# Half of a group's kernel-matrix transfers moved from SyncE's queue to GpSimd's

### What does this kernel compute?

```python
def _diag_scan(u, a_bar, b_bar, s0, reverse):
    bu = jnp.einsum('blgh,gph->blgp', u.astype(jnp.complex64), b_bar)
    a = jnp.broadcast_to(a_bar, (1, L) + a_bar.shape)
    a_cum, s = lax.associative_scan(_scan_combine, (a, bu), reverse=reverse, axis=1)
    ...
def _readout(s, c_mat):
    return jnp.einsum('blgp,ghp->blgh', s, c_mat).real
...
    y_lat = ((_readout(sl_f, c_mat[0]) + _readout(sl_b, c_mat[1])).reshape(Bn, L, D_SSM)
             + d * u_lat.astype(jnp.float32))
```

### What was edited?

SyncE issues the transfers t = 0..3 of a group and GpSimd t = 4..7, behind the same two waits (`KB` full, and the group that used the buffer before read out). GpSimd's count on semaphores of their own, and TensorE and ScalarE wait for both. GpSimd's loop stands behind the end of its state scan and ahead of its loads of the gates (`SGA`, `SGB`).

```diff
+        mi_loaded_late = [sem(f"mi_loaded_late{i}") for i in range(3)]
...
         def mi_count(l, q):
 
-            return 16 * T * (l * len(range(q % 3, 8, 3)) + q // 3 + 1)
+            return 16 * (T // 2) * (l * len(range(q % 3, 8, 3)) + q // 3 + 1)
...
                     pe.wait_ge(mi_loaded[x], mi_count(l, p))
+                    pe.wait_ge(mi_loaded_late[x], mi_count(l, p))
...
                             act.wait_ge(mi_loaded[x], mi_count(l, q - 3))
+                            act.wait_ge(mi_loaded_late[x], mi_count(l, q - 3))
...
                 pool.nop().then_inc(rec_done, 1)
+                for q in range(8):
+                    x = q % 3
+                    for side in range(2):
+                        banks.released(pool, ("kb", l, q, side))
+                    if q >= 3:
+                        banks.wait(pool, ("y", l, q - 3))
+                    for t in range(T // 2, T):
+                        pool.dma_start(MI[t * H:(t + 1) * H, x, :, :],
+                                       KB[:, x, :, 7 - t:15 - t, :].rearrange("p g t h -> p g (t h)")).then_inc(mi_loaded_late[x], 16)
...
                         banks.wait(sp, ("y", l, q - 3))
-                    for t in range(T):
+                    for t in range(T // 2):
                         sp.dma_start(MI[t * H:(t + 1) * H, x, :, :],
                                      KB[:, x, :, 7 - t:15 - t, :].rearrange("p g t h -> p g (t h)")).then_inc(mi_loaded[x], 16)
```

### Where does the old version spend its time?

The page is one execution under the profiler, slowest core; times in us unless marked ns, Lnnn a source line. Parts: engine busy times, 40 slices in busy tenths (PEclk is TensorE's granted clock), DMA queues, the critical chain, the costliest instruction groups (busy, mean ns, idle before and its releaser), DMA issues.

```text
span 2518.9 us, 29433 instructions
## 1 busy us (share of the span) xinstructions
PE 2128.4 (84%) x10959; PEld 1714.8 (68%) x10959; DVE 1620.5 (64%) x1815; ACT 1160.2 (46%) x1126; POOL 302.1 (12%) x321
## 2 busy tenths in 40 slices
PE   4979866686989999589746769999999999999994
PEld 1657746575777777467535658787878787878783
DVE  3483375255355544655742478888888888888886
ACT  2222241224212222323412347777777777777774
POOL 2025920011100000023930110000000000000000
PEclk9979987797999999789967879999999999999997
DMA  8556201351722222157113549999999999999993
GB/s 265 193 203 205 97 1 43 93 199 52 234 84 79 89 90 94 67 187 255 61 24 117 179 174 385 348 381 340 381 338 387 332 391 337 384 341 378 339 387 120
DMA packets 251783, 544.76 MB, mean 216 GB/s; under 512 B 13896, under 2 KB 66976, under 8 KB 251552
## 3 DMA queue, kind: packets, MB, share of 16 engines
q1 hardware_dynamic: 231968, 487.69, 54.3%
q0 software_dynamic: 8176, 32.25, 4.0%
q10 hardware_dynamic: 11552, 23.64, 2.5%
HBM read 519.38 MB, written 27.30 MB: 217 GB/s over the span
## 4 chain that ended last, share of the span: by engine, by line
PE 66%; DVE 11%; ACT 6%; issue 5%; DMA 5%; POOL 4%; SPq 2%; ACTq 0%; DVEq 0%; POOLq 0%
PE bank L459 57%; ACT split L1029 3%; DMA raw<-in_w_mod 2%; DVE split L1417 2%; PE bank L491 2%; SPq L2245 2%; POOL ssm_state L2121 1%; PE bank L721 1%; PE bank L916 1%; POOL scan_tmp L2117 1%; POOL scan_tmp L2116 1%; DVE block_in_f L1884 1%; POOL scan_tmp L2119 1%; DVE norm_tmp L1584 1%; DVE YA L1841 1%
## 5 line engine op out<-in xcount | busy, mean ns | idle before, releaser
L1417 DVE TENSOR_TENSOR split<-raw,split 128x2048 fp32r<-128x2048 f32 x221 | 511.1, 2322 | 360.0 <-ACT split L1029 359.2
L459 PE MATMUL bank<-split,block_in 128*128 128x512 f32 x2688 | 643.6, 396 | 23.9 <-DVE block_in L1422 16.1
L459 PEld LDWEIGHTS bank<-split,block_in 128*128 128x128 f32 x2688 | 505.7, 190 | 136.3 <-issue 19.9
L1029 ACT ACTIVATE split<-raw 128x2048 fp32r<-128x2048 f32 x221 | 422.4, 1916 | 236.4 <-PE bank L459 224.9
L459 PE MATMUL bank<-HT,split 128*128 128x512 f32 (+1 forms) x1824 | 382.5, 372 | 7.4 <-DVE HT L1422 3.7
L459 PEld LDWEIGHTS bank<-HT,split 128*128 128x128 f32 x1824 | 322.1, 192 | 65.5 <-DVE HT L1422 4.1
L459 PE MATMUL bank<-split,block_hidden 128*128 128x512 f32 x1344 | 314.9, 390 | 0.0
L459 PEld LDWEIGHTS bank<-split,block_hidden 128*128 128x128 f32 x1344 | 251.5, 188 | 52.4
L459 PE MATMUL bank<-split,HT 128*128 128x512 f32 (+1 forms) x816 | 179.6, 383 | 29.9 <-DVE HT L1422 25.0
L459 PEld LDWEIGHTS bank<-split,HT 128*128 128x128 f32 x816 | 148.1, 202 | 63.4 <-DVE HT L1422 26.1
L459 PE MATMUL bank<-split,hidden 128*128 128x512 f32 x528 | 130.8, 407 | 16.1 <-DVE YA L1872 15.3
(11 more groups left out here) (339 smaller groups left out, 2292.6 us busy)
## 6 DMA issues: line engine op xcount, KB each, us to landing
raw<-in_w_exp_up SPq DMA_DIRECT2D x56, 1024.0 KB, 7.9
raw<-in_w_mod SPq DMA_DIRECT2D x48, 1024.0 KB, 6.7
raw<-in_w_exp_down SPq DMA_DIRECT2D x48, 1024.0 KB, 7.2
raw<-in_w_exp_gate SPq DMA_DIRECT2D x40, 1024.0 KB, 7.4
raw<-in_w_in SPq DMA_DIRECT2D x26, 1024.0 KB, 5.3
exp_small<-in_w_exp_gate SPq DMA_DIRECT2D x24, 1024.0 KB, 7.4
exp_tok<-in_w_exp_gate SPq DMA_DIRECT2D x24, 1024.0 KB, 7.6
exp_x<-in_w_exp_up SPq DMA_DIRECT2D x24, 1024.0 KB, 7.5
```

Of the source, the lines that this page charges most:

```text
L459: ins = nc.tensor.matmul(outp, lhs(x, w), rhs(x, w), start=start and j == 0, stop=stop and j == 2)
L1029: nc.scalar.activation(split[:, slot, 0, :], src, ACT.Copy).then_inc(w_round, 1)
L1417: V_.tensor_tensor(split[:, slot, 1, :], src, split[:, slot, 0, :].bitcast(F), ALU.subtract).then_inc(w_split, 1)
```

### How long did it take before?

| | before |
|---|---|
| median of three runs | 2518.6 us |
| profiled execution, and its span | 2520.75 us, 2518.9 us |
| PE busy, DVE busy, ACT busy, POOL busy | 84%, 64%, 46%, 12% |
| mean granted clock of TensorE | 0.915 |
| output stage, layer 0 and layer 1 (first to last transfer issued) | 392.5 to 450.9 us, 1296.3 to 1357.5 us |

### What happened to the run time?

The edit saved 1.1% of the run time.

The changed kernel takes 2493.0 us (median of four runs, 2478.9 to 2498.1) against 2517.6 us before (four runs); the ratio is 0.9893, with a 95% interval of 0.9861 to 0.9926. It is faster by 24.6 us, near the 2497 us forecast and inside the range.

The account below looks back on a forecast made before the run. It took the output stages to be bound by a ring through DMA issue, eight transfers in series from SyncE. Shorter links, 6.9 us, and the end, 4.3 us, gave 22.4 us over two layers; likeliest 2497 us, range 2487 to 2512 us.

Parts of the forecast that it names:

- a link: Output stage, groups 0, 2 and 4: each link falls by 2.3 us from 6.8 us, three giving 6.9 us.
- GpSimd's half would land last: Within a group's link: GpSimd's four land about 4.5 us after the first issue, SyncE's four after 4.2 us.
- the last two groups: End of the output stage, groups 6 and 7: 12.96 us become some 8.6 us, a gain of 4.3 us.
- 11.2 us a layer and 22.4 us in all: Both output stages: three shorter links, 6.9 us, and the end, 4.3 us, in each of two layers.
- no term for TensorE's clock: Read-outs in the output stages: the forecast gave no gain or loss for the clock.
- the gate loads that now queue behind GpSimd's new work: GpSimd's queue after the transfers: needed some 45 us later, so nothing was counted for them.
- Its way to a slower kernel: GpSimd's transfers land after 11.0 us: links of 13.3 us, 52 us lost over both layers, 2571 us; slower had chance 0.08.

Follow-up runs that it names:

- the second split kernel: The changed kernel with 8 products of the identity added on TensorE ahead of the wait for groups 2, 4 and 6; 2481.8 us, ratio 0.9860 against the kernel before.

### Why was the prediction right, and which terms were off?

The main cause of the 24.6 us is what was forecast: in each of the output stage's eight steps (groups), the read-out used to wait for eight transfers issued in series by one engine, 0.64 us apart, on the path that sets the end, and now waits for four in series. The first issue to the last landing fell from 6.80 to 4.51 us for one group of layer 0. Along the chain of the two output stages the waits from VectorE's last piece to the read-out got 20.2 us shorter, and the read-outs on it, by TensorE's clock, 9.5 us; together these are the 29.75 us that the stages gave.

Two runs speak against a second queue as such: with whole groups put on the two queues in turn, as many transfers moved as in the change, the kernel took 2517.8 us, no faster than before (ratio 1.0001); with all eight on GpSimd and none on SyncE, 2512.1 us. In both a landing that the end of layer 0's stage waited for came late, 5.30 or 6.17 us after its issue, so they don't price the end of a stage. With TensorE kept busy ahead of the read-outs by added products of the identity, in both kernels, the split (half of a group's transfers on each queue) still took 21.4 us from the two output stages. That is no price at one clock: granted clocks were 0.95 and 0.94 without the split and 0.89 with it, and some of the added products stood on the chain without it.

- The forecast said a link, from a group's first issue to its last landing, of 6.8 us would become 4.5 us. Right in sum: 4.51 and 4.76 us in layer 0, 4.38 and 4.97 us in layer 1 (landing at 1299.07 and 1313.30 us, first issue at 1294.69 and 1308.33 us). It said that GpSimd's half would land last and SyncE's after 4.2 us. Wrong: with both queues at work SyncE's transfers land after 2.6 us, not 2.0 us, and end the link; GpSimd's take 512 ns each and 2.3 us.
- It said the last two groups would take 8.6 us instead of 12.96 us, since the read-out of the one hides the transfers of the other. Right in kind, the gain a little large: 9.14 us in layer 0, so 3.8 us and not 4.3 us; 3.6 us in layer 1.
- It made that 11.2 us a layer and 22.4 us in all for the shorter issue. That was 2.2 us too much: along the chain the waits got 10.1 us shorter in each layer, 20.2 us in all. Beside the end, one link of layer 0 was 6.42 us before (425.44 to 431.86 us), not 6.8 us, and its wait got only 1.7 us shorter.
- It had no term for TensorE's clock. That was the step that missed. In the kernel before a read-out followed 2.3 to 5.2 us of idle TensorE and ran mostly in pairs of 0.43 us, the 1.2 GHz level; with waits of 0.8 to 2.5 us more of it runs in pairs of 0.22 us, the 2.4 GHz level. The granted clock of the two stages rose from 0.76 and 0.77 to 0.81. The read-outs of groups 0, 2 and 4 in the chain got shorter by 1.67 + 0.72 + 0.88 us in layer 0 and 2.52 + 0.97 + 0.90 us in layer 1, that of group 7 by 1.73 and 0.15 us: 9.5 us. With the 20.2 us of the waits they make the 29.75 us of the stages.
- It counted nothing for the rest of the kernel, nor for the gate loads that now queue behind GpSimd's new work. In the rest 3.6 us were lost again: 1.82 us between the two output stages and 1.76 us after the second. Of these the store of the result took 7.38 us instead of 6.03 us in layer 0, and a gate load on the chain in layer 1 took 4.22 us instead of 3.06 us. What made these two longer wasn't tried; runs of the changed kernel differ by 19 us from one another, so 1 or 2 us of one profile settle little. The store took longer in the second split kernel too (6.64 us, with added products on TensorE) and 6.02 or 6.03 us in all four profiled kernels that keep a group on one queue. One thing stands beside it: GpSimd's four gate loads of 256 KB, issued from 383.5 us before, are issued from 437.6 us now, next to SyncE's weight loads, and the DMA engines moved 289 GB/s during the store instead of 184. With whole groups in turn the gate loads came late too, at 451.8 us, and that kernel gained nothing, so moving them is not what brought the gain.
- Its way to a slower kernel, GpSimd's transfers landing after 11 us, didn't come about: 2.3 us. The 11.0 us it took for the small loads at the start are a median of four: the two at the start took 15.5 us, the two at 621 and 627 us 4.8 us (medians). A milder form of it did show where GpSimd issued all eight transfers of a group: near the end of layer 0's stage one landed after 5.30 or 6.17 us.

So in place of 22.4 us the stages gave 20.2 us by shorter waits and 9.5 us by the clock; the losses outside left 26.5 us in the profiled run, and 24.6 us by the medians. That the total was close is luck in part: two terms that were left out have opposite signs, and the sum itself was 2.2 us too large.

The Trainium skill, "DMA: Bandwidth & Descriptors", section "Issuing engines are not separate DMA queues", says that transfers started by different engines run on the same 16 DMA engines, and that starting them from several at once saves only the time it takes to start them. The runs agree: 2517.8 us with whole groups in turn, 2493.0 us where the starting time within a group is halved. The page calls that time usually small beside the transfer. For one transfer it was the smaller part here too, 0.64 us against 2.0 us to land; eight in series were 8 x 0.64 = 5.1 us.

### What carries over to other kernels?

Where a consumer waits for several small transfers, count the issues that stand in series ahead of the last landing: eight at 0.64 us cost more here than the 2.0 us that the transfer takes, and splitting each group, not the groups, is what pays. When the wait between two TensorE pieces shrinks, look at what its matmuls cost behind it: of the 29.75 us in the two stages here, 9.5 us came from the clock. When small transfers leave the queue that also carries big loads, check what that queue sends next.

### What was not expected of the hardware?

- GpSimd issues these 32 KB transfers faster than SyncE: 512 ns each against 0.64 us from one to the next, and with all eight on GpSimd they land after 1.9 us (median) against 2.0 us for SyncE's. The Trainium skill, "DMA: Bandwidth & Descriptors", section "Issuing engine by pattern", calls the path from SyncE and ScalarE generally faster; for this shape the trace shows no such thing.
- With both queues at work on one group the transfers land later: after 2.6 us (SyncE) and 2.3 us (GpSimd), against 2.0 and 1.9 us where one queue has the whole group.
- Small transfers on GpSimd's queue lose their place ahead of SyncE's weight loads. With all eight on GpSimd the last of a group landed after 5.30 us, and with whole groups in turn after 6.17 us, both times just after two loads of 1 MB had been issued on SyncE's queue; in SyncE's own queue the same transfers ran ahead of these loads and took 2.0 us. That the loads are the cause is read from the times; no run left them out. In the changed kernel GpSimd starts its last four at 435.59 us and the weight loads follow at 437.88 us, and the read-out of group 7 follows that of group 6 without a wait. Section "SWDGE vs HWDGE vs iDMA" of the same page of the Trainium skill says that the queues of the two kinds feed different internal queues of a DMA engine, which takes from them in turn; the two landings agree with that.
- Eight products of the identity ahead of each of three read-outs a layer go with a faster kernel though they are work added to the changed one: 2481.8 us with them, 2493.0 us without, with a granted clock of 0.89 in the stages instead of 0.81. The stages account for 5.8 us of that; the rest wasn't followed, and one of the four runs without them took 2478.9 us.
